# Two float32r parts instead of three bfloat16 parts in the gather and scatter of a mixture-of-experts step, and down matrices laid two neighbouring rows to a partition

## What was changed

The activations are kept as two float32r parts (`xp`: a value written as float32r, and the float32 rest), with `pm` in float32r as well; the 32 sample rows of both parts share one tile, so the gather has five matmuls of 128 rows for each block instead of seven. The turn into `pgt` still reads a bfloat16 copy (`pmb`), which GpSimd writes with an operation of its own. `pgt` is float32r. ScalarE copies an expert output from PSUM to SBUF as float32 (`y`) and from there to the first part, and VectorE makes one subtraction for each half instead of two. The scatter has two float32r parts for the prompt tokens; for the sample tokens it multiplies in float32, once. The last pair of each layer reads `pgt` directly and not a float32 copy of it. The down matrices are loaded with rows 2p and 2p + 1 on partition p (8 KB in one piece) instead of rows p and 128 + p (two pieces of 4 KB), and so the hidden activations, and the columns of the shared expert's gate and up matrices, are taken with a step of two. The same lines, cut to their core:

```diff
+        xp = rounded("xp", [5, D], arena_at + 4 * XP_AT)
+        pm = rounded("pm", [3, REGION], arena_at + 4 * PM_AT)
+        pgt = rounded("pgt", [2, NT], arena_at + 4 * PGT_AT)
+        yy = rounded("yy", [2, D], mix_at)
+        full = lambda ap: ap.bitcast(F32)
...
-            act.activation(xb[rows, part_at(t, 0)], x_tok[rows, t, :], ACT.Copy).then_inc(s_xb, 1)
+            act.activation(xp[rows, 2 * t, :], x_tok[rows, t, :], ACT.Copy).then_inc(s_xb, 1)
...
-                    ins = pe.matmul(ps[:, 4 + j, 0:NT], wg[:, c, j * P:(j + 1) * P], xT[:, c, 0:NT], start=c == 0,
+                    ins = pe.matmul(ps[:, 4 + j, 0:NT], wg[:, c, j:DE:2], xT[:, c, 0:NT], start=c == 0,
...
+            ch(v.tensor_copy(pmb, full(pm[:, :, :])))
...
+                m = ROWS[t]
+                lo = xp[0:P, 2 * t + 1, :] if t < 2 else xp[NSA:2 * NSA, 4, :]
+                v.wait_ge(s_xb, 3 * L + t + 1)
+                v.tensor_tensor(lo, x_tok[0:m, t, :], full(xp[0:m, 2 * t, :]), ALU.subtract).then_inc(s_rest, 1)
...
-                pool.tensor_tensor(pm, eo[:, 0], eo[:, 1], ALU.add).then_inc(s_pm[L], 1)
-                pool.wait_ge(s_pm[L], PM_STEPS * i + 10)
+                pool.tensor_tensor(pm[:, :, :], eo[:, 0], eo[:, 1], ALU.add).then_inc(s_pm[L], 1)
+                pool.tensor_tensor(pmb, eo[:, 0], eo[:, 1], ALU.add).then_inc(s_pm[L], 1)
+                pool.wait_ge(s_pm[L], PM_STEPS * i + 11)
...
-                for tile in range(7):
-                    m = 3 * NSA if tile == 6 else P
+                for tile in range(5):
                     ins = pe.matmul(ps[:, TOK_A + k % 2, (c % 2) * REGION:(c % 2 + 1) * REGION],
-                                    xb[0:m, tile, c * P:(c + 1) * P], pm[0:m, tile // 3, :],
-                                    start=tile == 0, stop=tile == 6)
+                                    xp[:, tile, c * P:(c + 1) * P], pm[:, tile // 2, :],
+                                    start=tile == 0, stop=tile == 4)
...
-                    ins = pe.matmul(ps[CAP * u:CAP * u + CAP, turn_bank(q), at:at + w], pm[0:m, t, first:first + CAP],
+                    ins = pe.matmul(ps[CAP * u:CAP * u + CAP, turn_bank(q), at:at + w], pmb[0:m, t, first:first + CAP],
...
-                ins = pe.transpose(ps[:, WORK, j * P:(j + 1) * P], MO["h"][:, j * P:(j + 1) * P], ident)
+                ins = pe.transpose(ps[:, WORK, j * P:(j + 1) * P], MO["h"][:, j:DE:2], ident)
...
-            pe.wait_ge(s_yc[L], 4 * n + 4)
-            for part in range(3):
-                for d in range(4):
-                    pe.matmul(ps[32 * d:32 * d + 32, ACC_SAMPLES, 0:256], pgt[:, q, 2 * P:NT],
-                              yb[:, part, 256 * d:256 * d + 256], start=False, stop=False)
+            pe.wait_ge(s_yb[L], 4 * n + 2)
+            for d in range(4):
+                pe.matmul(ps[32 * d:32 * d + 32, ACC_SAMPLES, 0:256], full(pgt[:, q, 2 * P:NT]),
+                          MO["y"][:, 256 * d:256 * d + 256], start=False, stop=False)
+            pe.wait_ge(s_yc[L], 2 * n + 2)
             for t in range(2):
                 if t and between:
                     between()
-                for part in range(3):
+                for part in range(2):
                     for hf in range(2):
                         pe.matmul(ps[:, 2 * t + hf, :], pgt[:, q, t * P:(t + 1) * P],
-                                  yb[:, part, hf * BANK:(hf + 1) * BANK], start=False, stop=False)
+                                  yy[:, part, hf * BANK:(hf + 1) * BANK], start=False, stop=False)
...
-                    act.activation(yb[:, 0, hf * BANK:(hf + 1) * BANK], ps[:, TOK_A + hf, :],
+                    act.activation(MO["y"][:, hf * BANK:(hf + 1) * BANK], ps[:, TOK_A + hf, :],
                                    ACT.Copy).then_inc(s_yb[L], 1)
                 for hf in range(2):
-                    act.wait_ge(s_yc[L], 4 * n + hf + 1)
                     half = slice(hf * BANK, (hf + 1) * BANK)
-                    act.activation(yb[:, 1, half], MO["y_rest"][:, half], ACT.Copy).then_inc(s_yb[L], 1)
+                    act.wait_ge(s_yb[L], 4 * n + hf + 1)
+                    act.activation(yy[:, 0, half], MO["y"][:, half], ACT.Copy).then_inc(s_yb[L], 1)
...
-                    v.wait_ge(s_yb[L], 4 * n + hf + 1)
-                    v.tensor_tensor(MO["y_rest"][:, half], ps[:, TOK_A + hf, :], yb[:, 0, half],
-                                    ALU.subtract).then_inc(s_yc[L], 1)
-                for hf in range(2):
-                    half = slice(hf * BANK, (hf + 1) * BANK)
                     v.wait_ge(s_yb[L], 4 * n + hf + 3)
-                    v.tensor_tensor(yb[:, 2, half], MO["y_rest"][:, half], yb[:, 1, half],
+                    v.tensor_tensor(yy[:, 1, half], MO["y"][:, half], full(yy[:, 0, half]),
                                     ALU.subtract).then_inc(s_yc[L], 1)
...
-                        (ring[:, slot, 4096:6144].rearrange("p (j n) -> p j n", j=2), wd.rearrange("(j p) n -> p j n", p=P))]
+                        (ring[:, slot, 4096:6144].rearrange("p (j n) -> p j n", j=2), wd.rearrange("(p j) n -> p j n", j=2))]
```

More of the change, by code:

```diff
@@ L21 @@
 BF16 = mybir.dt.bfloat16
+F32R = mybir.dt.float32r
 ALU = mybir.AluOpType
@@ L180, in build @@
         xT = sb("xT", [P, NC, NTP])
+        mix_at = -(-nc.sbuf_base // 32) * 32
         mixT = sb("mixT", [P, 8, NT])
@@ L195, in build @@
         row_head = misc[:, MISC - NH:MISC]
+        arena_at = -(-nc.sbuf_base // 32) * 32
         arena = sb("arena", [P, 16900])
@@ L224, in build @@
         OD["k"] = OD["qk"][:, 1].rearrange("p g (i t) -> p g i t", t=NT)
[L225 to L232, removed]
@@ L234, in build @@
-        MO["shg"], MO["sh"] = (MO["yb"].rearrange("p k n -> p (k n)")[:, k * 2 * NT:(k + 1) * 2 * NT].rearrange(
+        XP_AT, PM_AT, PGT_AT, WR_AT = 2 * D, 7 * D, 7 * D + 3 * REGION, 10496
+        MO, _ = cut([("ln", (D,)), ("y", (D,)), ("xp", (5, D)), ("pm", (3, REGION)), ("pgt", (2, NT)),
+                     ("eo", (2, 3, REGION // 2)), ("h", (DE,)), ("hT", (2, P)), ("sg", (DE,)), ("own_gate", (2,)),
+                     ("pmb", (3, REGION // 2)), ("gsum", (18,)), ("cur", (3, 4)), ("slots", (CAP,)), ("pad", (20,))])
@@ new lines, in build @@
+        late, _ = cut([("wr", (NC, NE)), ("lgt", (NTP,)), ("rb", (NE,)), ("scores", (3, NE)), ("biased", (3, NE)),
+                       ("top", (24, 8)), ("grest", (3, NE)), ("gparts", (9, NE // 2)),
+                       ("gs", (3, 8)), ("gt", (3, 64)), ("eq", (3, 64)), ("rank", (3, 8)), ("t8", (3, 8)),
+                       ("rep", (3, NE)), ("sel", (3, NE)), ("gate", (3, NE)), ("pos", (3, NE)), ("cnt", (16,)),
+                       ("counts", (66,)), ("own", (NE,)), ("lead", (NE,)), ("ends", (NE,)), ("lead_sel", (3, NE)),
+                       ("rows", (NE // 2,)), ("tab", (CAP,)), ("xg", (NC, REGION))], WR_AT)
@@ new lines, in build, with rounded @@
+        MO.update(late)
+        def rounded(name, shape, at):
+            return nc.alloc_sbuf_tensor_at(name, [P] + shape, F32R, offset=at)
+        xp = rounded("xp", [5, D], arena_at + 4 * XP_AT)
[3 more added lines that the diff above has]
+        full = lambda ap: ap.bitcast(F32)
+        MO["shg"], MO["sh"] = (mixT[:, :, :].rearrange("p j t -> p (j t)")[:, k * 2 * NT:(k + 1) * 2 * NT].rearrange(
@@ L244, in build @@
         gparts = MO["gparts"].rearrange("p k n -> p (k n)").bitcast(BF16).rearrange("p (t k n) -> p t k n", t=3, k=3)
[L245 to L250, removed]
+        pmb = MO["pmb"].rearrange("p t n -> p (t n)").bitcast(BF16).rearrange("p (t n) -> p t n", t=3)
+        f_samp, ln_scratch = MO["y"], MO["ln"]
         eo_flat = MO["eo"].rearrange("p k t n -> p (k t n)")
@@ L1163, in build @@
         s_pm = per_layer("s_pm")
-        PM_STEPS, PM_DONE, FIRST = 12, 10, 0
+        PM_STEPS, PM_DONE, FIRST = 13, 10, 0
         s_ga = per_layer("s_ga")
@@ L1177, in build @@
         s_own = per_layer("s_own")
-        s_plast = sem("s_plast")
-        pgt_last = MO["wr"].rearrange("p c e -> p (c e)")[:, 0:NT]
+        s_xz = sem("s_xz")
         def iterations(eng):
@@ L1204, in moe_pos_pe @@
         def moe_pos_pe(pe, L):
-            pe.wait_ge(s_sel, 3 * L + 1)
+            pe.wait_ge(s_sel, 4 * L + 1)
             pe.wait_ge(s_const, 36)
@@ L1232, in moe_shared_pe @@
                         moe_pos_pe(pe, L)
-                    ins = pe.matmul(ps[:, 6 + j, 0:NT], wu[:, c, j * P:(j + 1) * P], xT[:, c, 0:NT], start=c == 0,
+                    ins = pe.matmul(ps[:, 6 + j, 0:NT], wu[:, c, j:DE:2], xT[:, c, 0:NT], start=c == 0,
                                     stop=c == NC - 1)
@@ L1344, in moe_pos_dve @@
             ch(v.scalar_tensor_tensor(out=pos, in0=pos, scalar=-1.0, in1=M["lead_sel"], op0=ALU.add, op1=ALU.add))
[L1345 to L1348, removed]
+            ch(v.tensor_copy(pos[NSA:2 * NSA, 2, :], pos[0:NSA, 2, :]))
             v.sem_inc(s_pos, 1)
@@ L1362, in moe_first_slots_dve @@
```

(48 more changed lines are left out.)

## What the kernel has to compute

```python
scores = jax.nn.sigmoid(jnp.einsum('nd,de->ne', xf, w_router))      # 288 x 64
...                                                                 # group-limited top 8 of 64
x_disp = jnp.zeros((n_blocks * MOE_BLOCK, D)).at[dest].set(xf[tok_sorted])
def expert_block(args):
    xb, e = args
    hb = jax.nn.silu(xb @ w_gate[e]) * (xb @ w_up[e])               # 1024 -> 256
    return hb @ w_down[e]                                           # 256 -> 1024
...
routed = jax.ops.segment_sum(y_sorted * gate_sorted[:, None], tok_sorted, num_segments=N)
shared = (jax.nn.silu(xf @ ws_gate) * (xf @ ws_up)) @ ws_down
return routed + shared
```

## The kernel as it stood

| | before |
|---|---|
| time, median of 3 runs (lowest to highest) | 1598.1 us (1594.96 to 1598.79) |
| span of the profiled execution | 1589.5 us |
| TensorE matmul busy (PE) | 1529.5 us, 96% |
| VectorE (DVE), ScalarE (ACT), GpSimd (POOL) busy | 507.4, 420.3, 288.9 us |
| main DMA queue | 105264 packets, 536.76 MB, 86.8% of 16 engines |
| chain of waits, share of PE | 89% |
| of it up (L1536), down (L1558), scatter (L1574), gather (L1503) | 28%, 14%, 10%, 9% |

### One profiled run, no edit

One profiled execution on the slowest core, in us unless ns is written; L12 is line 12 of the kernel. 1 busy time (PEld: TensorE's weight loads), 2 busy tenths in 40 slices (PEclk: granted clock), 3 DMA queues, 4 the chain that ended last, 5 costly groups with the idle time before them and its releaser, 6 DMA issues.

```text
span 1589.5 us, 26348 instructions
## 1 busy us (share of the span) xinstructions
PE 1529.5 (96%) x9766; PEld 817.1 (51%) x9828; DVE 507.4 (32%) x1345; ACT 420.3 (26%) x848; POOL 288.9 (18%) x623
## 2 busy tenths in 40 slices
PE   9898999999999999999999899999999999999996
PEld 7564544544445444447578776645444454444442
DVE  2636622222222222223023333742223222222224
ACT  1254222222222222222022332512222222222223
POOL 0000323222232223100000300132223222232200
PEclk9999999999999999999999999999999999999998
DMA  9998999999999999975288486999999999999991
GB/s 313 339 333 306 369 399 390 388 377 370 384 386 389 374 367 388 388 300 203 89 323 302 178 301 226 403 366 418 383 368 388 387 389 375 367 388 384 391 373 44
DMA packets 107040, 540.70 MB, mean 340 GB/s; under 512 B 10805, under 2 KB 14773, under 8 KB 72820
## 3 DMA queue, kind: packets, MB, share of 16 engines
q1 hardware_dynamic: 105264, 536.76, 86.8%
q0 software_dynamic: 1664, 3.26, 0.6%
q10 hardware_dynamic: 68, 0.08, 0.0%
HBM read 535.63 MB, written 59.58 MB: 374 GB/s over the span
## 4 chain that ended last, share of the span: by engine, by line
PE 89%; DVE 6%; issue 2%; ACT 2%; DMA 1%; POOL 0%; DVEq 0%; ACTq 0%
PE ps L1536 28%; PE ps L1558 14%; PE ps L1574 10%; PE ps L1503 9%; PE ps L1887 6%; PE ps L548 3%; PE ps L1846 3%; PE ps L2141 2%; PE ps L1567 2%; PE ps L1520 1%; PE ps L2041 1%; PE ps L1544 1%; PE ps L2157 1%; PE ps L2200 1%; PE ps L2222 1%
## 5 line engine op out<-in xcount | busy, mean ns | idle before, releaser
L1536 PE MATMUL ps<-ring,arena 128*64 128x512 f32 x2048 | 450.4, 592 | 0.0
L1536 PEld LDWEIGHTS ps<-ring,arena 128*64 128x64 f32 x2048 | 147.1, 137 | 291.4 <-issue 291.4
L1558 PE MATMUL ps<-ring,arena 128*64 128x512 f32 x1024 | 233.8, 598 | 1.3 <-ACT arena L1653 1.3
L1574 PE MATMUL ps<-arena 128*128 128x512 bf16 x682 | 162.2, 379 | 9.9 <-issue 9.9
L1476 POOL TENSOR_SCALAR arena<-arena 128x64 bf16<-128x64 f32 x360 | 168.3, 493 | 6.0 <-POOLq L1472 6.0
L1482 POOL TENSOR_TENSOR arena<-arena 128x576 bf16<-128x576 bf16 x30 | 38.3, 1277 | 682.3 <-PE ps L1520 682.3
L1503 PE MATMUL ps<-arena 128*128 128x192 bf16 (+1 forms) x1792 | 159.3, 246 | 1.9 <-issue 1.1
L1503 PEld LDWEIGHTS ps<-arena 128*128 128x128 bf16 (+1 forms) x1792 | 150.2, 98 | 11.1 <-issue 3.6
L1660 ACT ACTIVATE arena<-ps 128x512 bf16<-128x512 f32 x124 | 74.0, 597 | 221.3 <-PE ps L1558 221.3
L1725 DVE TENSOR_TENSOR arena<-ps,arena 128x512 f32<-128x512 f32 x124 | 85.8, 692 | 146.3 <-ACT arena L1660 146.3
L1737 DVE SCALAR_TENSOR_TENSOR arena<-arena,ps 128x256 f32<-128x256 f32 x64 | 30.7, 480 | 304.4 <-ACT arena L1669 304.4
(11 more groups left out here) (350 smaller groups left out, 1308.8 us busy)
## 6 DMA issues: line engine op xcount, KB each, us to landing
ring<-in_w_exp_gate SPq DMA_DIRECT2D x128, 1024.0 KB, 8.7
ring<-in_w_exp_up SPq DMA_DIRECT2D x128, 1024.0 KB, 10.8
ring<-in_w_exp_down SPq DMA_DIRECT2D x128, 1024.0 KB, 7.7
out_dil_kv_sample<-in_cache_dil_kv SPq DMA_DIRECT2D x8, 4080.0 KB, 33.5
ring<-in_w_in_odd SPq DMA_DIRECT2D x6, 3072.0 KB, 13.9
out_dil_kv_sample<-in_cache_dil_kv SPq DMA_DIRECT2D x8, 2032.0 KB, 22.0
ring<-in_cache_dil_kv SPq DMA_DIRECT2D x4, 2048.0 KB, 9.6
ring<-in_cache_dil_kv SPq DMA_DIRECT2D x32, 256.0 KB, 9.0
```

The lines of the kernel that those rows point to most:

```text
L1536: ins = pe.matmul(ps[64 * u:64 * u + CAP, WORK, :], MO["xg"][:, c, WINDOWS[2 * q + u]:WINDOWS[2 * q + u] + CAP], w[:, c], start=c == 0, st ...
L1558: ins = pe.matmul(ps[64 * u:64 * u + CAP, TOK_A + hf, :], MO["hT"][:, j, 64 * u:64 * u + CAP], w[:, j, hf * BANK:(hf + 1) * BANK], start=j ...
L1574: pe.matmul(ps[:, 2 * t + hf, :], pgt[:, q, t * P:(t + 1) * P], yb[:, part, hf * BANK:(hf + 1) * BANK], start=False, stop=False)
```

## A guess before measuring

TensorE was taken to pace the expert loops, with transfers close behind limiting the gain: 41 us back in the middle stretches and about 18 us in the others, so 1598 - 59, about 1539 us; predicted 1538 us, range 1510 to 1630.

## On the chip

The kernel now needs 2.4% less time.

| | before | after |
|---|---|---|
| time, median of 4 runs | 1598.04 us | 1558.38 us (1555.29 to 1563.19) |
| ratio, 95% interval | | 0.976 (0.9737 to 0.9783) |
| span of the profiled execution | 1589.5 us | 1558.0 us |
| PE busy | 1529.5 us, 96% | 1508.4 us, 97% |
| DVE, ACT, POOL busy | 507.4, 420.3, 288.9 us | 411.4, 400.1, 325.7 us |

What follows compares the result with a forecast made beforehand.

Steps and rivals of the forecast that it cites:

- TensorE sets the pace: Both expert loops: TensorE is the limit, busy 317.0 of 320 us in the middle of the first, 33.0 us a turn.
- A float32r pass streams as fast as a bfloat16 one: Scatter and gather matmuls: one float32r pass assumed to cost what one bf16 pass does, 0.23 us at 512 columns.
- The rival of four passes for narrow matmuls: Gather: float32r at 192 columns runs four passes, 12.8 us instead of 5.0, about 1785 us; any slower result 0.20.
- The scatter's term: Expert loops' scatter: eight 512-column matmuls a pair instead of twelve, at 0.23 us each, 1.8 us less a turn.
- the sample columns: Scatter for sample tokens: four float32 matmuls in side-by-side column tiles replace twelve bf16 ones, about even in time.
- The gather's term: Expert loops' gather: 40 matmuls of 192 columns instead of 56, 0.10 us each against 0.089, 1.0 us less a turn.
- The transfers were to hold the loop at 30.7 us a turn or above: Expert loops: at 0.93 busy, transfers need 30.7 us a turn, so not all of TensorE's 2.8 us comes back.
- The layout of the down matrices: Down-matrix loads: whole 8 KB rows may make the transfers' 30.7 us a turn a little less.

## Afterwards

### Why the prediction was right in direction and too high in size

The kernel became faster, from 1598.0 to 1558.4 us (ratio 0.976, 0.9737 to 0.9783), because TensorE sets the pace of the expert loops and the scatter gives it less to do: twelve bfloat16 matmuls of 512 columns for each pair became eight in float32r. With the scatter side of the change put alone into the kernel before, the time fell from 1592.6 to 1562.4 us, 30.2 us, and the turn of the loop (four experts) from 33.01 to 32.03 us. The gather side, seven bfloat16 matmuls of 192 columns per block turned into five in float32r, brought a quarter: a kernel that had both sides but not the new layout of the down matrices took 11.0 us less, 8 us by its turn (31.77 us). The new layout brought nothing: without it the ratio was 0.9756. The forecast was 1538 us, 59 us of gain; 39.7 us came.

**TensorE sets the pace: right.** The reading came from its busy share in the stretch of the loop, 317.0 of 320 us, and not from the average of the page. After the change it is 319.5 of 320 us, neither kernel's TensorE waits for a transfer in its expert loops, and the pieces of the turn that changed add up to the turn's difference (1.18 against 1.16 us).

**A float32r pass streams as fast as a bfloat16 one: right.** No row could show it ahead. Eight scatter matmuls of 512 columns take 0.92 us more than four (1.96 us from 535.46 to 537.42, 1.04 us from 521.77 to 522.81), 0.23 us each, where bfloat16 took 0.22. The rival of four passes for narrow matmuls, with which the kernel would have become slower, did not occur: the gather's matmuls of 192 columns took 0.121 us and not 0.32. (The forecast gave 1785 us for it; its own terms give about 1790.)

**The scatter's term was mis-sized: 1.8 us a turn forecast, 1.0 measured.** It priced every matmul at 0.23 us, and two things were left out. First, eight float32r matmuls in a row take 1.96 us, 0.12 us more than eight times 0.23, while twelve in bfloat16 took 2.60 us (from their first weight load at 542.37 us, as the first matmul's record is missing, to 544.97), 0.217 each. So a pair saves 0.64 us and not 0.9. Why the row of eight costs the 0.12 us more is not shown. Second, the sample columns were put down as even, but four float32 matmuls (eight records) in column tiles take 0.57 us to the start of what follows where twelve bfloat16 ones took 0.44, 0.13 us back for each pair. That leaves 0.51 us a pair, 1.0 us a turn.

**The gather's term failed: 1.0 us a turn forecast, about 0.25 measured, 0.17 with the new layout.** The sum took 0.10 us for a float32r matmul against 0.089 in bfloat16, a guess that the load would hide a little less well. At this width it is the load that sets the time, and the streaming hides behind it. The weight load of a 128 x 128 tile shows 192 ns in four bytes and 98 ns in bfloat16:

```profile
L1503 PEld LDWEIGHTS ps<-arena 128*128 128x128 bf16 (+1 forms) x1792 | 150.2, 98 | 11.1 <-issue 3.6
```

```profile
L1491 PEld LDWEIGHTS ps<-pm,xp 128*128 128x128 f32 x1280 | 150.5, 192 | 6.6 <-issue 3.8
```

Both groups keep the weight path busy for the same 150 us, 1792 loads in one and 1280 in the other, and 29% fewer matmuls bought almost nothing. (These durations are longer than the spacing of the matmuls, 0.089 and 0.121 us, so successive loads overlap, and a duration is good for comparison only.) Two measurements show the cause. When the same matmuls streamed 128, 192 or 256 columns they took 0.120, 0.121 and 0.126 us, so the columns do not set their time. When 24 of the 40 of a turn loaded only 64 weight columns, streaming the same 192, the turn fell from 31.85 to 31.27 us and the ratio to 0.9634: 0.024 us for each, to about the 0.097 us that the group's busy time gives ((136.8 - 0.4 x 154.9) / 768, with 136.8 us for the group with halved loads and 154.9 us with full ones). The Trainium skill (TensorE: Matmul & The Clock Gate, section Weight-path perf modes — Fast Weight Load (FWL) and DoubleRow) has fast weight load on when the number of weights is 128 and the input is not FP32; if float32r counts as FP32 there, by that rule the change switched it off, and 98 against 192 ns agrees. The Trainium skill, in the section LDWEIGHTS (loading the stationary operand) of the same page, gives the load as columns / 1.2 ns, so 107 ns for 128 columns and 53 ns for 64, an estimate from that page. The spacing, 0.121 us with full loads and less with half ones, goes the same way; the profile shows the loads themselves longer, at 192 and 135 ns, and the measurement decides.

The group row of the kernel with halved loads, from which the 136.8 us come:

```profile
L1492 PE MATMUL ps<-pm,xp 128*64 128x192 f32 (+1 forms) x1280 | 136.8, 261 | 2.1 <-issue 1.2
```

**The transfers were to hold the loop at 30.7 us a turn or above: not reached.** The forecast took only about two thirds of TensorE's 2.8 us a turn on these grounds. The kernel never came near: TensorE's own turn stayed at 31.85 us. With the old 4 KB pieces the DMA share was 0.96 to 1.00 in the loop's stretches and TensorE still had no idle time; even at the 31.27 us a turn of the kernel with halved loads it had none. Where the transfers would begin to hold the loop was not tried. So this limit was read from a share and not from a wait, and it hid part of the error: without it the same sum would have said 2.8 x 32 = 90 us, about 1508 us. That the forecast came within 20 us of the measured time is in part luck, as TensorE's saving was put 1.6 us a turn too high and a limit that never acted took some of it away again.

**The layout of the down matrices.** Larger pieces did make the transfers cheaper (share 0.94 instead of 0.96 at the same 385 GB/s), but nothing waited for them. The step of two costs a little on TensorE: the weight loads of the hidden activations' transposes went from 142 to 196 ns, they show 139 ns where the layout alone was undone, and the turn with the layout is 31.85 us against 31.77 without. The gather's own 0.26 us a turn less these 0.08 us is about the 0.17 measured with both.

### What to carry to other kernels

Fewer matmuls save time only as far as streaming sets their time. Before a matmul is moved from bfloat16 to float32r, put the longer weight load beside the columns that stream behind it: at 512 columns the change from three parts to two paid, at 192 it hardly did. Columns up to 256 came almost free, so fewer loads with more columns each look better for the same work; a gather cut that way was not tried.

A high DMA share next to a busy engine is not yet a limit. Look for a wait of the engine for a transfer: TensorE had none in the expert loops here, before or after.

### What the hardware showed that was not expected

- A float32r matmul with a 128-column weight load of its own took 0.120 to 0.126 us with 128 to 256 columns streamed, against 0.089 us for bfloat16 at 192. At 512 columns the two are 0.23 and 0.22 us.
- Four-byte weights of 64 columns (135 ns) still take longer to load than bfloat16 weights of 128 columns (98 ns).
- In the transposes of the hidden activations, four-byte weights read with a step of two elements show 196 ns for a load instead of 142. The gather's four-byte loads show 192 ns without any step, so 142 is not what such a load shows everywhere.
- At a DMA share of 1.00 over 190 us (407 GB/s), TensorE, whose weights these transfers bring, showed no idle time.
